# Twelve normed tiles turned by VectorE in 32x32 pieces in place of TensorE

## The edit

Of the tiles of each of the two stages, tiles 0 to 5 are no longer turned by TensorE. VectorE turns them straight from `XN` into `HT`, with 16 transposes a tile, each of 32 partitions and 256 elements (eight blocks of 32x32), spread between its additions. TensorE and ScalarE leave out their part for these tiles; tiles 6 and 7 go as before. ScalarE's squares, which overwrite an `XN` buffer, now wait for VectorE's transposes of the tile that lay there; the counts of the semaphores follow.

```diff
         def act_out_squares(st, i, stored):
             C.wait_ge(res_done, st.res + i + 1)
-            C.wait_ge(x_turned, st.turn + 2 * i - 2)
+            if i >= 2:
+                C.wait_ge(ht_v, st.v + i - 1)
...
         class PairStep:
-                self.turn, self.a, self.v = x_turned.block(2 * NT), ht_a.block(NT), ht_v.block(NT)
+                self.by_pe = range(NT - 2, NT) if sq else range(NT)
+                self.turn, self.a, self.v = x_turned.block(2 * len(self.by_pe)), ht_a.block(len(self.by_pe)), ht_v.block(NT)
...
         def pe_out_pairs(...):
-                    if p and i == 1:
+                    if p and i == 1 and 0 in st.by_pe:
                         pe_pair_turn(st, 2 * p - 2)
                     if p and i == 3:
                         pe_more(2 * p - 2)
-                        pe_pair_turn(st, 2 * p - 1)
+                        if 0 in st.by_pe:
+                            pe_pair_turn(st, 2 * p - 1)
...
         def act_pairs_rms(...):
                 act_pair_first(st, p)
-                if p:
-                    act_turned(st, 2 * p - 2)
-                    act_turned(st, 2 * p - 1)
...
+        def dve_tile_turn(st, t, quarters):
+            if t < 0:
+                return
+            V.wait_ge(xn_done, st.xn + t + 1)
+            for a in quarters:
+                for q in range(4):
+                    at = 128 * t + 32 * a
+                    m = vec.transpose(HT[32 * q:32 * q + 32, :, at:at + 32],
+                                      XN[t % 2][32 * a:32 * a + 32, :].rearrange("p (k q c) -> p k q c", q=4, c=32)[:, :, q, :])
+                if a == 3:
+                    m.then_inc(ht_v.sem, 1)
...
         def dve_pairs_rms(...):
             for p in range(st.first, 4):
                 dve_pair(st, p, 1)
+                dve_tile_turn(st, 2 * p - 2, (0, 1))
                 dve_pair(st, p, 2)
-                if p:
-                    dve_turned(st, 2 * p - 2)
+                dve_tile_turn(st, 2 * p - 2, (2, 3))
                 dve_pair(st, p, 3)
-                if p:
-                    dve_turned(st, 2 * p - 1)
+                dve_tile_turn(st, 2 * p - 1, (0,))
                 dve_pair(st, p, 4)
+                dve_tile_turn(st, 2 * p - 1, (1,))
                 dve_out_norm(st, 2 * p, gains)
                 dve_pair(st, p, 5)
+                dve_tile_turn(st, 2 * p - 1, (2, 3))
                 dve_pair(st, p, 6)
```

More of the change, by code:

```diff
@@ L1189, in sp_window @@
             load_k(w_o1[1], e_w_out[0][:, 512:1024], d_w[0])
[L1193 to L1198, removed]
-                self.turn, self.a, self.v = x_turned.block(2 * NT), ht_a.block(NT), ht_v.block(NT)
-                self.proj, self.res = proj_done.block(NT), res_done.block(NT)
         def load_tile(src, t, st):
@@ L1215, in act_turned @@
         def act_turned(st, t):
-            C.wait_ge(x_turned, st.turn + 2 * t + 1)
+            C.wait_ge(x_turned, st.turn_n(t) + 1)
             act.activation(HT[:, 0:4, 128 * t:128 * t + 128], tiled(bank(4), 4), ACT.Copy).then_inc(ht_a.sem, 1)
         def act_turned_rest(st, t):
-            C.wait_ge(x_turned, st.turn + 2 * t + 2)
+            C.wait_ge(x_turned, st.turn_n(t) + 2)
             act.activation(HT[:, 4:8, 128 * t:128 * t + 128], tiled(bank(5), 4), ACT.Copy).then_inc(ht_v.sem, 1)
         def dve_turned(st, t):
-            V.wait_ge(x_turned, st.turn + 2 * t + 2)
+            V.wait_ge(x_turned, st.turn_n(t) + 2)
             vec.tensor_copy(HT[:, 4:8, 128 * t:128 * t + 128], tiled(bank(5), 4)).then_inc(ht_v.sem, 1)
@@ L1268, in __init__, with turn_n, a_n @@
                 self.over = [(self.made, 7 * n), (self.p1_done, n), (self.passed, 5 * n), (self.added, 4 * n)]
+            def turn_n(self, t):
+                return self.turn + 2 * (t - self.by_pe[0])
+            def a_n(self, t):
+                return self.a + max(t - self.by_pe[0], 0)
             def weight(self, r, c):
@@ L1308, in pe_pair_turn @@
         def pe_pair_turn(st, t):
-            P.wait_ge(ht_a, st.a + t)
+            P.wait_ge(ht_a, st.a_n(t))
             P.wait_ge(ht_v, st.v + t)
@@ L1323, in pe_more @@
                 if more is not None and t < NT - 1:
-                    P.wait_ge(ht_a, st.a + t + 1)
+                    P.wait_ge(ht_a, st.a_n(t + 1))
                     P.wait_ge(ht_v, st.v + t + 1)
@@ L1742, in pe_fox_ahead @@
         def pe_fox_ahead():
-            P.wait_ge(ht_a, out1.a + 4)
             P.wait_ge(ht_v, out1.v + 4)
@@ L2507, in pe_mixer_ahead @@
         def pe_mixer_ahead():
-            P.wait_ge(ht_a, out2.a + 4)
             P.wait_ge(ht_v, out2.v + 4)
```

## The program it belongs to

```python
def rms_norm(x, g):
    xf = x.astype(jnp.float32)
    y = xf * lax.rsqrt(jnp.mean(xf * xf, axis=-1, keepdims=True) + EPS)
    return (y * g.astype(jnp.float32)).astype(x.dtype)

def mla_swa_layer(...):
    ...
    return x + (o * jax.nn.silu(gate)) @ w_out      # first output stage

def fox_layer(x, g_in, w_in, b_f, w_out):
    h = rms_norm(x, g_in)                           # its norm
    z = h @ w_in
    ...
    return x + (o.reshape(B, S, FOX_WIDTH) * jax.nn.silu(gate)) @ w_out   # second output stage
# behind it rms_norm(x, g_final), whose rows the mixer multiplies with its w_in
```

## Baseline

| what | value |
|---|---|
| time, median of 3 runs | 2379.09 us (2378.26 to 2380.63) |
| span of the profiled execution | 2377.0 us |
| TensorE matmuls busy | 2293.3 us (96%) |
| VectorE busy | 1268.5 us (53%) |
| ScalarE busy | 580.5 us (24%) |
| GpSimd busy | 654.2 us (28%) |
| mean granted TensorE clock | 0.990 |
| window 545 to 632 us, first stage: TensorE, VectorE, GpSimd busy | 87.00, 34.67, 39.10 us |
| window 1256 to 1340 us, second stage: TensorE, VectorE, GpSimd busy | 81.36, 34.67, 33.11 us |

### Its profile

How to read it: one execution, slowest core, us unless ns; L and a number is a source line. 1 busy time by engine, 2 the same in 40 slices (tenths; PEclk the granted TensorE clock), 3 DMA queues, 4 the chain that set the end, 5 groups by cost and what they waited for, 6 DMA issues and landing times.

```text
span 2377.0 us, 26007 instructions
## 1 busy us (share of the span) xinstructions
PE 2293.3 (96%) x9753; PEld 1335.1 (56%) x9753; DVE 1268.5 (53%) x2617; ACT 580.5 (24%) x1341; POOL 654.2 (28%) x533
## 2 busy tenths in 40 slices
PE   8899999999999999999999999999999999969996
PEld 4676657664444444444444566774464464457884
DVE  4544424454477787776764546667541144652217
ACT  2344433331122222212121211112110031111115
POOL 1000000025435445345346000001752105512215
PEclk9999999999999999999999999999999999979998
DMA  7000210032011101011025310111343012287976
GB/s 239 1 1 1 89 36 1 1 108 98 24 29 36 31 23 36 18 36 36 18 89 168 111 36 14 45 36 40 129 170 123 0 71 99 99 294 233 313 241 264
DMA packets 134973, 204.38 MB, mean 86 GB/s; under 512 B 17480, under 2 KB 75720, under 8 KB 134840
## 3 DMA queue, kind: packets, MB, share of 16 engines
q1 hardware_dynamic: 127208, 183.61, 23.1%
q0 software_dynamic: 6768, 18.80, 2.9%
q10 hardware_dynamic: 864, 0.22, 0.0%
HBM read 172.26 MB, written 36.19 MB: 88 GB/s over the span
## 4 chain that ended last, share of the span: by engine, by line
PE 88%; DVE 4%; POOL 3%; DMA 2%; issue 2%; ACT 1%; SPq 0%; POOLq 0%; ACTq 0%; DVEq 0%
PE banks L172 82%; PE banks L175 6%; DMA arena<-x_scratch 1%; POOL arena L1474 1%; POOL arena L1492 0%; DVE arena L931 0%; POOL arena L1469 0%; POOL arena L260 0%; POOL arena L1475 0%; POOL out_dram L3679 0%; POOL arena L1477 0%; DMA x_scratch<-arena,slots 0%; DVE arena L2075 0%; DVE arena L470 0%; DMA out_dram<-arena 0%
## 5 line engine op out<-in xcount | busy, mean ns | idle before, releaser
L172 PE MATMUL banks<-arena 128*128 128x512 f32 (+13 forms) x8203 | 2148.2, 451 | 39.2 <-DVE arena L483 10.5
L172 PEld LDWEIGHTS banks<-arena 128*128 128x128 f32 (+4 forms) x8203 | 1174.4, 182 | 919.3 <-issue 829.4
L175 PE MATMUL banks<-arena 128*128 128x128 f32 (+2 forms) x1456 | 206.2, 277 | 23.4 <-DMA arena<-x_scratch,slots 6.4
L175 PEld LDWEIGHTS banks<-arena 128*128 128x128 f32 (+2 forms) x1456 | 166.4, 140 | 89.2 <-issue 65.7
L260 POOL TENSOR_TENSOR arena<-arena 128x1 f32<-128x1 f32 (+1 forms) x93 | 78.4, 843 | 454.9 <-DVE arena L2741 311.8
L2205 POOL TENSOR_TENSOR arena<-arena 128x512 f32<-128x512 f32 (+3 forms) x160 | 154.4, 967 | 166.0 <-ACT arena L2016 146.4
L1469 POOL TENSOR_TENSOR arena<-arena 128x512 f32<-128x512 f32 x4 | 9.3, 2320 | 574.6 <-PE banks L175 455.1
L2016 ACT ACTIVATE arena<-arena 128x512 f32<-128x512 f32 (+4 forms) x160 | 81.6, 576 | 314.4 <-DVE arena L2107 313.3
L2075 DVE TENSOR_TENSOR arena<-arena 128x512 f32<-128x512 f32 (+3 forms) x160 | 105.1, 714 | 28.4 <-ACT arena L2008 28.3
L2107 DVE TENSOR_TENSOR arena<-arena,banks 128x512 f32<-128x512 f32 (+4 forms) x160 | 89.6, 625 | 1.1 <-PE banks L175 1.1
L2059 DVE SCALAR_TENSOR_TENSOR arena<-banks,arena 128x512 f32<-128x512 f32 (+3 forms) x128 | 61.4, 540 | 36.5 <-PE banks L172 36.5
(11 more groups left out here) (348 smaller groups left out, 1769.2 us busy)
## 6 DMA issues: line engine op xcount, KB each, us to landing
arena<-in_w_gate_up_dram SPq DMA_DIRECT2D x17, 2048.0 KB, 10.9
x_scratch<-arena SPq DMA_DIRECT2D x40, 512.0 KB, 2.9
arena<-in_w_down_dram SPq DMA_DIRECT2D x17, 1024.0 KB, 12.2
arena<-in_o_w_in_dram SPq DMA_DIRECT2D x32, 512.0 KB, 5.4
arena<-x_scratch SPq DMA_DIRECT2D x32, 512.0 KB, 6.1
arena<-in_x_dram SPq DMA_DIRECT2D x16, 512.0 KB, 7.1
arena<-in_w_in_dram SPq DMA_DIRECT2D x16, 512.0 KB, 7.2
arena<-in_w_xkv_dram SPq DMA_DIRECT2D x4, 2048.0 KB, 11.7
```

The source lines that it names most:

```text
L172: return pe.matmul(o, a, b, start=start, stop=stop)
L175: return pe.transpose(o, a, ident)
```

## On the chip

The edit cost 0.85% of the run time.

The changed kernel takes 2399.52 us (median of 4 runs, 2397.07 to 2400.38) against 2379.04 us before: 1.0085 times the time before, 95% interval 1.007 to 1.0099. That is 20.5 us slower. The profiled execution took 2399.36 us, its span is 2398.1 us.

The account below looks back on a forecast made before the run. VectorE was taken to become the limit of the two changed stages, 22 us a pair against TensorE's 13.8 us; six pairs add 49 us to the time before, giving 2430 us, range 2400 to 2470.

Parts of the forecast that it names:

- The main cause: Stages with root-mean-square norms: VectorE, given 32 pieces a pair, becomes the limit, 22 us a pair against TensorE's 13.8 us.
- what TensorE needs for a pair: Stages with root-mean-square norms: 28 matmuls of 0.43 us and two turnings of 0.88 us, 13.8 us a pair.
- Six pairs of 8.2 us: Three pairs in each of two stages take pieces: 6 x (22 - 13.8) = 49 us added.
- the prediction's own 22 us for VectorE: VectorE's pair with pieces: 10.6 us of pieces, 8.2 us of other work, some 3 us of waits.
- the case that it gave a chance of 0.05: The changed kernel is faster than the one before by over 0.2%, chance 0.05.
- the price of a piece: VectorE's 32x256-element pieces, back to back: estimated 0.33 us each, 10.6 us a pair; no row has such a piece.
- the end of the stage (the last tiles' norms on VectorE): TensorE can run only four products ahead, and the last tiles' norms end the stage on VectorE; no size given.
- The rest of VectorE's pair: Seven additions 4.5 us, two norms 3.4 us, two small steps 0.3 us, and some 3 us of waits around norms.
- the slowing by GpSimd that the prediction left open: GpSimd's slowing of VectorE in the changed stages may add a little; no size given.
- TensorE's restarts: TensorE's restarts in the changed stages may add a little to the time; no size given.
- The way to the other side: Pieces cost near 0.15 us, 5 us a pair, and fill waits; VectorE keeps up with TensorE's 12 us; about 2370 us.

## Review

### Why the prediction was right in direction, in part by luck, and wrong in size

The prediction was 2430 us (2400 to 2470), slower by 49 us of work; the kernel became slower by 20.5 us, to 2399.5 us.

**The main cause, which was foreseen.** The pieces fill VectorE until it, and no longer TensorE, sets the pace of the stage. The 32 pieces of a pair take 14.3 us; with them VectorE needs 26.3 us a pair, where TensorE needs 24.1 us without turnings. When the pieces of the first two tiles were made twice in each stage, 64 pieces of 0.447 us, 28.6 us, the kernel took 28.5 us more. That a TensorE freed of 10.5 us of turnings would not give them back was right.

**The step that failed: what TensorE needs for a pair.** The prediction took 28 matmuls of 0.43 us and two turnings, 13.8 us. Each of these float32 matmuls shows as two records of 0.43 us, so a pair is 56 records, 24.1 us, and 25.8 us with the turnings. The row was at hand: between two turnings stood 40 records for five products of four matmuls. So TensorE was given half of its time, and VectorE's excess came out at 8.2 us a pair where it is 0.5 us against the old pair and 2.2 us against a pair without turnings. Six pairs of 8.2 us made the 49 us.

**Where the direction was luck.** With the right pair for TensorE and nothing else changed, the prediction's own 22 us for VectorE would have kept up with TensorE's 24.1 us, and its sum would have been a gain of 10.5 us, the case that it gave a chance of 0.05. That VectorE is the slower one is true only because its pair took 26.3 us and not 22, most of that the price of a piece. Two errors and a term that was missing partly made up for one another.

**What replaced it.** With both pairs as measured the same sum, six pairs of 0.5 us, gives 3 us, far too little. The prediction named the end of the stage (the last tiles' norms on VectorE) but gave it no term; most of the rest of the loss is there. In the last pair VectorE still has tile 5's pieces to make when TensorE is through with its products, so TensorE stood 8.9 us in each stage before it turned tile 6. Before, it ran through there. With this turning freed of its wait for tile 5's pieces, the kernel took 2388.5 us, 11 us less. With pieces for four tiles a stage and none in the last pair, it took 2380.1 us against 2379.0 us before: nearly all of the loss is gone, and so is the gain of 7.0 us, in shorter waits for the same backlog and the clock behind them.

**The price of a piece** was put at 0.33 us, which neither of the rows named for it gives; it was 0.447 us from start to start, 14.3 us a pair in place of 10.6. The row of 256 elements had 0.40 us, and that would have been nearer. The Trainium skill states in "Vector Engine (DVE) Microarchitecture Reference", section 3.8 on the reshape front-end, that a 32x32 transpose sustains one element per cycle per lane. The trace does not contradict it: an addition of 512 elements took 0.69 us and a piece of 256 took 0.436 us, 0.25 us less for 256 elements less, about 1 ns an element if both carry the same fixed part. That they do is not shown, since the pieces had one size.

**The rest of VectorE's pair**, 8.2 us of work and 3 us of waits, was about right: 26.3 less 14.3 is 12.0 us. The norms in it took 2.28 us each, not 1.7: of the 16 norms the median was 2.28 us, where it was 1.29 us before. Whether that is the slowing by GpSimd that the prediction left open, no run isolates.

**TensorE's restarts**, which "may add a little", added about 7.5 us by the trace: TensorE ran at the lower clock behind the 8.9 us waits (5.7 us) and behind one of 3.9 us (1.8 us). With products of constants in the two gaps of 8.9 us the kernel took 2394.8 us, 4.8 us less.

**The way to the other side**, pieces at 0.15 us, did not come true. Those 0.15 us belong to an operation with one element per partition.

The account by waits and clock gives 18.8 us for the 20.2 us by which the two stages grew. The 1.4 us left in them were not followed up, nor the shifts outside them, which come to 0.9 us of the profiled execution's 21.1.

### What to carry to other kernels

Before two engines are weighed against each other, take each one's period from the timeline, from an event of one round to the same event of the next, and not from a count of instructions in the source times the duration of a record. Work moved off the pacing engine brings something only while the other engine's round stays shorter than what is left of the first; where it doesn't, the backlog is paid where the pacing engine next needs a result, at the end of the stage at the latest, and a TensorE that stood may pay again with its clock, as it did here. A counter shared by two kinds of work ties the later to the earlier even where the data doesn't.

### What the runs showed of the hardware

- A transpose on VectorE of 32 partitions and 256 float32 elements in strided pieces took 425 to 442 ns over 192 of them, 0.447 us from start to start, also while GpSimd was at work. The norm over 1024 elements on the same engine took 1.28 us in some places, 2.28 us in others and 5.52 us once in each kernel; the pieces showed no such spread.
- After TensorE stood for 8.9 us, the granted clock was 0.50 and eight transposes took 1.97 us in place of 1.04 us. In the kernel whose tile 6 did not wait for tile 5's pieces it stood for 4.1 us in both stages: in the first the eight transposes took 1.15 us and the 24 records behind them 7.13 us in place of 5.55, in the second 1.97 and 6.02 us. Behind a wait of 3.9 us the clock fell to 0.50 as well.
- Ten products of constants in each of the two gaps of 8.9 us made the changed kernel 4.8 us faster.
